# Three-pass branch and GLU products, output matrices on VectorE, one-hot products in two parts

### What is the reference?

```python
def hybrid_mixer(h, ...):
    z = h @ w_in
    q, k, v, xr, gr, u, gates = jnp.split(z, cuts, axis=-1)
    o_attn = window_attention(q, k, v, attn_sink)
    xc = centred_dwconv(xr, conv_w, conv_b)
    o_lru = gelu(gr) * (rg_lru_dir(xc, ..., False) + rg_lru_dir(xc, ..., True))
    hr, hi = s5_dir(u, ..., False) + s5_dir(u, ..., True)
    y = hr @ c_re - hi @ c_im + d_skip * u
    zg = gelu(y) @ w_glu + b_glu                      # (512, 512) @ (512, 1024)
    o_ssm = zg[..., :512] * sigmoid(zg[..., 512:])
    g = sigmoid(gates.reshape(b, l, 3, 1024))
    proj = einsum('blkw,kwd->blkd', [o_attn, o_lru, o_ssm], w_branch)   # w_branch (3, 512, 1024)
    return sum(proj * g, axis=2) @ w_out

x = x + hybrid_mixer(rms_norm(x, norm1_g), ...)
x = x + hier_moe(rms_norm(x, norm2_g), ...)           # 16 experts, 2 of 4 in the chosen group per token
out = rms_norm(x, final_norm_g)
```

### What was edited?

The branch and GLU products become three float32r passes: their weight slabs join the ring of split slabs, and the attention, recurrence, GELU and GLU outputs are split into a high part (ScalarE, for attention VectorE) and a low part (VectorE). The output matrices of the first tile, and half of those of the other three, are computed on VectorE; the backward states are turned later. The low halves of the copies into the state-space matrices are issued by SyncE in place of ScalarE. Weights of the output product are loaded in one go during the GLU, and those of the first two experts only after the last output product. The one-hot products of the first three token tiles come before the ranks of the last tile.

```diff
...
 SSM_STEPS = {
-    (0, 0): [("R", 0)], (0, 2): [("K", 0)], (0, 3): [("M", 0)], (0, 4): [("K", 1), ("Y", 0)], (0, 5): [("Z", 0), ("M", 1)],
-    (0, 6): [("Y", 1)], (0, 7): [("K", 2), ("Z", 1)],
-    (2, 0): [("M", 2)], (2, 2): [("K", 3), ("Y", 2)], (2, 3): [("Z", 2), ("M", 3)],
-    (2, 5): [("Y", 3)], (2, 6): [("Z", 3)],
+    (0, 2): [("K", 0)], (0, 3): [("M", 0), ("R", 0), ("O", 1)], (0, 4): [("K", 1), ("Y", 0)], (0, 5): [("Z", 0), ("M", 1)],
+    (0, 6): [("O", 2), ("Y", 1)], (0, 7): [("K", 2), ("Z", 1)],
+    (2, 0): [("O", 3), ("M", 2)], (2, 1): [("E", 0)], (2, 2): [("K", 3), ("Y", 2), ("E", 1)], (2, 3): [("Z", 2), ("M", 3)],
+    (2, 4): [("E", 2)], (2, 5): [("Y", 3)], (2, 6): [("Z", 3), ("E", 3)],
 }
...
-    order = [arg for step, arg in EARLY if step == "P"]
-    order += [("g", 1, d) for d in range(1, KT)]
-    return order + [("g", b, d) for b in (0, 2) for d in range(KT)]
+    order = [arg for step, arg in EARLY if step == "P"] + [("g", 1, 1)]
+    for n in range(KT // 2):
+        order += [("p", 1, n)] + [("g", 1, d) for d in (2 * n + 2, 2 * n + 3) if d < KT]
+    for n in range(KT // 2):
+        order += [("g", 0, 2 * n), ("g", 0, 2 * n + 1), ("p", 0, n)]
+    order += [("g", 2, d) for d in range(KT)]
+    return order + [("z", n) for n in range(CT)] + [("p", 2, n) for n in range(KT // 2)]
...
         ossm = U[:, :].rearrange("p (c t) -> p c t", c=CT)
-        branch_in = (oatt, olru, ossm)
+        wout = r1[:, 0:WL * HS].rearrange("p (n w) -> p n w", n=WL)
+        oatth = xch = xhi
+        oattl, olrul = [act_r[:, i * 2048:(i + 1) * 2048].rearrange("p (c t) -> p c t", c=CT) for i in range(2)]
+        xcl = olruh = xc_r[:, :].rearrange("p (c t) -> p c t", c=CT)
+        ossmh = late_r[:, :].rearrange("p (c t) -> p c t", c=CT)
+        ossml = U_r[:, :].rearrange("p (c t) -> p c t", c=CT)
+        branch_in = [(oatth, oattl), (olruh, olrul), (ossmh, ossml)]
         uT = oatt
...
+        def output_factors(d, ct):
+            cols = slice(d * GP + 4 * ct, d * GP + 4 * ct + 4)
+            def power_up(r):
+                rows = pw[:, r, 0:L + 1, cols] if d == 0 else pw[:, r, L::-1, cols]
+                return bc(rows.rearrange("p j g -> p g j"), 3, C)
+            def c_of(r):
+                return bc(cc[:, r, 4 * ct:4 * ct + 4, :], 2, L + 1)
+            return power_up, c_of
         def wn_halves(ct):
...
                         ssm_matrices(ct)
-                if key[0] == "g" and key[1] != 2 and key[2] % 2 == 0:
-                    load_plain((4 if key[1] == 0 else 0) + key[2] // 2)
-            for n in range(len(last_slabs)):
-                if n < WL:
-                    if n == 0:
-                        sp.wait_ge(full["big"], BIG.index(("p", 0, KT - 1)) + 1)
-                    if n == WP:
-                        sp.wait_ge(full["big"], BIG.index(("g", 2, KT - 1)) + 1)
-                else:
-                    sp.wait_ge(full["big"], slab_last_job(last_slabs[n - WL][0]) + 1)
-                load_slab(last_slabs, n, WL, wlate, last_in)
-                if n == WL - 1:
+                if key in (("z", 1), ("z", 2), ("z", 3), ("p", 2, 0)):
+                    if key == ("z", 1):
+                        sp.wait_ge(full["tp"], TP.index(("y3", CT - 1)) + 1)
+                    n = 2 * (m - ORDER.index(("z", 1)))
+                    for i in range(n, n + 2):
+                        load_slab(last_slabs, i, WL, wout, last_in)
+                if key == ("p", 2, 1):
+                    sp.wait_ge(full["big"], BIG.index(("g", 2, KT - 1)) + 1)
                     for t in range(NT):
...
-            sp.wait_ge(full["tp"], TP.index(("y3", CT - 1)) + 1)
             for h in range(2):
-                expert_w13(h, h)
                 expert_w2(h, h)
...
                 if t == NT - 1:
-                    sp.wait_ge(x1_sq, 2 * NT)
-                    expert_w13(3, 3)
+                    sp.wait_ge(full["big"], BIG.index(("wo", NT - 1, 1)) + 1)
+                    expert_w13(0, 0)
+                    expert_w13(1, 1)
                 sp.wait_ge(h2_ready, t + 1)
...
             expert_w13(2, 2)
+            sp.wait_ge(x1_sq, 2 * NT)
+            expert_w13(3, 3)
             sp.wait_ge(w13_lo, KC)
...
             pool.wait_ge(full["big"], BIG.index(("pv", KT - 1)) + 1)
-            for ct in range(CT):
+            for ct in range(1, CT):
                 b = ct % 2
...
                 tv = [t.rearrange("p (g j c) -> p g j c", g=4, j=L + 1) for t in (tmpC, tmpD)]
-                for d in range(2):
-                    cols = slice(d * GP + 4 * ct, d * GP + 4 * ct + 4)
-                    def power_up(r):
-                        rows = pw[:, r, 0:L + 1, cols] if d == 0 else pw[:, r, L::-1, cols]
-                        return bc(rows.rearrange("p j g -> p g j"), 3, C)
-                    def c_of(r):
-                        return bc(cc[:, r, 4 * ct:4 * ct + 4, :], 2, L + 1)
-                    link(nc.gpsimd.tensor_tensor(tv[0], power_up(0), c_of(0), MUL))
-                    link(nc.gpsimd.tensor_tensor(tv[1], power_up(1), c_of(1), MUL))
-                    link(nc.gpsimd.tensor_tensor(cp[:, b, 2 * d].rearrange("p g m -> p (g m)"), tmpC, tmpD, SUB))
-                    link(nc.gpsimd.tensor_tensor(tv[0], power_up(0), c_of(1), MUL))
-                    link(nc.gpsimd.tensor_tensor(tv[1], power_up(1), c_of(0), MUL))
-                    link(nc.gpsimd.tensor_tensor(tmpC, tmpC, tmpD, ADD))
-                    nc.gpsimd.tensor_scalar(cp[:, b, 2 * d + 1].rearrange("p g m -> p (g m)"), tmpC, -1.0, None,
-                                            MUL).then_inc(cp_ready, 1)
-                    pool.wait_ge(cp_ready, 2 * ct + d + 1)
+                power_up, c_of = output_factors(0, ct)
+                link(nc.gpsimd.tensor_tensor(tv[0], power_up(0), c_of(0), MUL))
+                link(nc.gpsimd.tensor_tensor(tv[1], power_up(1), c_of(1), MUL))
+                link(nc.gpsimd.tensor_tensor(cp[:, b, 0].rearrange("p g m -> p (g m)"), tmpC, tmpD, SUB))
+                link(nc.gpsimd.tensor_tensor(tv[0], power_up(0), c_of(1), MUL))
+                link(nc.gpsimd.tensor_tensor(tv[1], power_up(1), c_of(0), MUL))
+                link(nc.gpsimd.tensor_tensor(tmpC, tmpC, tmpD, ADD))
+                nc.gpsimd.tensor_scalar(cp[:, b, 1].rearrange("p g m -> p (g m)"), tmpC, -1.0, None,
+                                        MUL).then_inc(cp_ready, 1)
+                pool.wait_ge(cp_ready, ct)
...
-            def plain_weights(key):
-                slabs, slots, ring, done = ((last_slabs, WL, wlate, last_in) if key[0] != "p" or key[1] == 2 else
-                                            (plain_slabs, WP, wplain, plain_in))
-                n = index_of(slabs, key)
-                pe.wait_ge(done[n % slots], slab_count(slabs, n, slots))
-                return ring[:, n % slots, :]
+            def out_weights(n, h):
+                i = index_of(last_slabs, ("wo", h, n))
+                pe.wait_ge(last_in[i], 16)
+                return wout[:, i, :].rearrange("p (k c) -> p k c", k=2)
...
                 pe.wait_ge(*lo_done(m))
-                return [w[:, m % 2, :].rearrange("p (k c) -> p k c", k=KT) for w in (wh, wl)]
-            def channels(key, w, rhs, ks):
+                return [w[:, m % 2, :] for w in (wh, wl)]
+            def channels(key, w, rhs, ks, before_k=lambda k: None):
...
                 for k in range(ks):
-                    ins = mmul(bank[:, :], w[:, k, :], rhs[:, k, :], start=(k == 0), stop=(k == ks - 1))
+                    before_k(k)
+                    mmul(bank[:, :], w[0][:, k, :], rhs[0][:, k, :], start=(k == 0), stop=False)
+                    mmul(bank[:, :], w[0][:, k, :], rhs[1][:, k, :], start=False, stop=False)
+                    ins = mmul(bank[:, :], w[1][:, k, :], rhs[0][:, k, :], start=False, stop=(k == ks - 1))
                 ins.then_inc(full["big"], 1)
...
-                w = split_weights(key)
-                bank = pe_bank(pe, "big", key)
-                for k in range(KT):
+                w = [a.rearrange("p (k c) -> p k c", k=KT) for a in split_weights(key)]
+                def turned(k):
                     if key == ORDER[0]:
                         pe.wait_ge(*emptied("big", ("x", k)))
-                    mmul(bank[:, :], w[0][:, k, :], hnh[:, k, :], start=(k == 0), stop=False)
-                    mmul(bank[:, :], w[0][:, k, :], hnl[:, k, :], start=False, stop=False)
-                    ins = mmul(bank[:, :], w[1][:, k, :], hnh[:, k, :], start=False, stop=(k == KT - 1))
-                ins.then_inc(full["big"], 1)
+                channels(key, w, (hnh, hnl), KT, turned)
             def branch(b, d):
-                w = plain_weights(("p", b, d // 2)).rearrange("p (k c) -> p k c", k=CT)
-                channels(("p", b, d), w[:, :, (d % 2) * P:(d % 2 + 1) * P], branch_in[b], CT)
+                w = [a.rearrange("p (k c) -> p k c", k=CT)[:, :, (d % 2) * P:(d % 2 + 1) * P]
```

(173 more changed lines are left out.)

26 lines of the change are left out of this document (15 added, 11 removed).

### What does the profiler show before the change?

The page is one execution under the profiler, slowest core; times in us unless marked ns, Lnnn a source line. Parts: engine busy times, 40 slices in busy tenths (PEclk is TensorE's granted clock), DMA queues, the critical chain, the costliest instruction groups (busy, mean ns, idle before and its releaser), DMA issues.

```text
span 805.7 us, 10103 instructions
## 1 busy us (share of the span) xinstructions
PE 706.4 (88%) x3458; PEld 476.7 (59%) x3458; DVE 420.0 (52%) x718; ACT 331.3 (41%) x496; POOL 335.0 (42%) x443
## 2 busy tenths in 40 slices
PE   1988899988999999699989999999956999999940
PEld 1865667676656656466767744355555677776620
DVE  2797746694555444362352012311475777777617
ACT  6426668644455531013224310021225566666503
POOL 2482936344777778978840200000051333333000
PEclk9998999999999999899999999999969999999985
DMA  7330231223022033142045391470049899999436
GB/s 230 95 95 28 78 79 28 53 66 93 27 78 79 1 78 83 49 105 78 28 105 131 82 313 57 146 271 27 26 132 290 268 348 338 343 340 333 154 127 257
DMA packets 113824, 111.54 MB, mean 138 GB/s; under 512 B 15707, under 2 KB 101879, under 8 KB 113720
## 3 DMA queue, kind: packets, MB, share of 16 engines
q1 hardware_dynamic: 104384, 99.10, 39.3%
q0 software_dynamic: 6288, 10.31, 4.0%
q10 hardware_dynamic: 3112, 1.61, 0.8%
HBM read 104.49 MB, written 12.66 MB: 145 GB/s over the span
## 4 chain that ended last, share of the span: by engine, by line
PE 64%; POOL 10%; issue 9%; DVE 9%; ACT 4%; POOLq 1%; DMA 1%; ACTq 1%; SPq 0%; DVEq 0%
PE big L834 9%; PE big L1086 7%; PE big L1162 7%; PE big L844 6%; PE big L845 6%; PE big L846 6%; PE tp L814 4%; PE sc L1139 4%; PE sc L1141 4%; PE sc L1140 4%; POOL X L703 3%; POOL X L699 3%; PE big L1021 2%; PE big L904 2%; PE tp L1117 1%
## 5 line engine op out<-in xcount | busy, mean ns | idle before, releaser
L844 PE MATMUL big<-hnh,wh 128*128 128x512 f32 x336 | 138.7, 413 | 5.2 <-DVE wl L469 5.2
L845 PE MATMUL big<-hnl,wh 128*128 128x512 f32 x336 | 133.1, 396 | 0.0
L846 PE MATMUL big<-hnh,wl 128*128 128x512 f32 x336 | 132.9, 395 | 0.0
L844 PEld LDWEIGHTS big<-hnh,wh 128*128 128x128 f32 x336 | 64.6, 192 | 27.7 <-issue 8.0
L469 DVE TENSOR_TENSOR wl<-wraw,wh 128x1024 fp32r<-128x1024 f32 x36 | 53.9, 1503 | 43.8 <-ACT wh L1240 42.6
L845 PEld LDWEIGHTS big<-hnl,wh 128*128 128x128 f32 x336 | 64.7, 193 | 13.5 <-issue 1.0
L846 PEld LDWEIGHTS big<-hnh,wl 128*128 128x128 f32 x336 | 64.3, 191 | 14.2
L1086 PE MATMUL big<-wlate,mix 128*128 128x512 f32 x128 | 57.8, 597 | 1.8 <-DVE mix L1732 1.5
L1162 PE MATMUL big<-r,late 128*128 128x512 f32 x128 | 57.8, 594 | 1.5 <-DVE late L1948 1.3
L834 PE MATMUL big<-act,wplain 128*128 128x512 f32 x128 | 57.6, 593 | 0.0
L1139 PE MATMUL sc<-w13h,xgTh 128*128 128x512 f32 x128 | 52.1, 407 | 6.0 <-DVE xgTl L1977 3.5
(11 more groups left out here) (300 smaller groups left out, 1345.8 us busy)
## 6 DMA issues: line engine op xcount, KB each, us to landing
r<-in_moe_w SPq DMA_DIRECT2D x32, 1024.0 KB, 11.7
wraw<-in_w_in SPq DMA_DIRECT2D x38, 512.0 KB, 4.0
act<-in_moe_w SPq DMA_DIRECT2D x8, 1024.0 KB, 11.5
h<-in_moe_w SPq DMA_DIRECT2D x8, 1024.0 KB, 11.5
wlate<-in_w_out SPq DMA_DIRECT2D x8, 512.0 KB, 4.0
r<-in_x SPq DMA_DIRECT2D x4, 512.0 KB, 6.2
wraw<-in_w_in SPq DMA_DIRECT2D x8, 256.0 KB, 3.6
wplain<-in_w_branch SPq DMA_DIRECT2D x4, 512.0 KB, 4.4
```

Of the source, the lines that this page charges most:

```text
L844: mmul(bank[:, :], w[0][:, k, :], hnh[:, k, :], start=(k == 0), stop=False)
L845: mmul(bank[:, :], w[0][:, k, :], hnl[:, k, :], start=False, stop=False)
L846: ins = mmul(bank[:, :], w[1][:, k, :], hnh[:, k, :], start=False, stop=(k == KT - 1))
```

### How fast was the old version?

| What | Value |
|---|---|
| Time, median of 3 runs | 810.77 us |
| Profiled execution: time, span | 807.39 us, 805.7 us |
| TensorE busy | 706.4 us (88%) |
| VectorE busy | 420.0 us (52%) |
| ScalarE busy | 331.3 us (41%) |
| GpSimd busy | 335.0 us (42%) |
| Mean granted clock of TensorE | 0.959 |
| High part of a slab (ScalarE, L1240), mean | 1049 ns |
| Low part of a slab (VectorE, L469), mean | 1503 ns |
| Chain that ended last: TensorE, GpSimd, VectorE | 64%, 10%, 9% |

### What was predicted before the run?

TensorE was taken to bound the kernel between 190 and 530 us, waiting only some 16 us. The terms 23 + 8.7 - 3 - 1.5 - 1 gave 26 us saved, so 785 us, range 777 to 796.

### Did it help?

Change in run time: -1.3%.

The changed kernel takes 801.09 us (median of 4 runs, 795.67 to 801.96) against 810.99 us before (4 runs): a ratio of 0.9872, 95% interval 0.9843 to 0.9901. It is faster by 9.9 us where 26 us were forecast. The profiled execution took 800.98 us; its span of 799.3 us is 6.4 us under that of the profile before.

What follows compares the result with a forecast made beforehand.

Steps and rivals of the forecast that it cites:

- The shorter products: Branch and GLU products: three f32r passes take 0.70 us against 0.88 us, saving 0.18 us on each of 128, about 23 us.
- The 1.5 us counted there for waits on the added parts: Last GLU tile: its two parts ahead of branch 2 were to cost 1.5 us more.
- a few late splits should cost 3 us: Weight slabs: sixteen more are split on ScalarE and VectorE behind 5.6 us of passes; a few late ones cost 3 us.
- The ten microseconds of the block: First tile's output matrices on VectorE: twelve operations near 0.7 us each, starting when attention ends, estimated at 10 us.
- The case against a faster kernel: Attention and branches: two-slab ring starves, some 24 slabs wait 1.5 us each, with late expert weights 814 us; slower: 0.04.
- The wait for the matrices: First tile: TensorE's 7.2 us wait for GpSimd's output matrices goes, and about 1.5 us of slow passes after it.
- the 8.7 us counted for the first tile: Gain in the sum from the 7.2 us wait for output matrices and about 1.5 us of slow passes after it.
- ends at 313 us: GpSimd's state scan: ends at 313 us and is now needed only around 330.
- Late expert loads, counted at 1 us: Expert weights: later loads of the first experts cost 1 us.
- The one-hot products, counted at nothing: Routing: 9.68 us of products start early, but last tile's ranks queue behind 7.3 us and VectorE has 8 us left; nothing counted.

### Why was the prediction wrong in size?

It named the right direction (faster) and the right bound, TensorE's own queue between 190 and 530 us (its waits there, read as some 16 us, add up to 17.0 us), and missed the size: 785 us forecast, range 777 to 796, 801.09 us measured.

**The shorter products were right, and close in sum partly by luck.** The forecast took 0.18 us off each of 128 products. In branch 0 a product in three passes takes 0.68 us where a plain one took 0.88 us. In the GLU and branch 2, which hold 64 of the 128, it takes 0.70 us where it took 0.86 us: TensorE's busy time there fell from 55.4 to 45.0 us, by 10.4 us and not 11.5. The 1.5 us counted there for waits on the added parts did not come either, since the two waits of 0.39 and 0.92 us stand where the kernel before had one of 0.90 us. The stage shrank from 57.8 to 47.5 us. Attention with 32 products shrank by 4.7 us, where 5.8 us were forecast.

**The main cause: VectorE's block of matrix operations stood in front of a low part that TensorE needed next.** The step that failed is the term "a few late splits should cost 3 us". It measured 12.3 us: TensorE stopped twice for low parts of weight slabs, which VectorE had not yet subtracted, 4.16 and 2.72 us, and ran slowly behind these stops, 2.5 and 2.95 us more. The ten microseconds of the block were estimated well (303.10 to 313.02 us, though twelve operations at the 0.7 us named would make 8.4 us); its price was not. The ring holds two slabs, 11 us of passes, and when the block began TensorE was already 4 us into the first. The case against a faster kernel named this very thing and was kept out of the sum. (Its own price, 24 slabs at 1.5 us, is 36 us, which with the rest of the sum gives some 818 us and not the 814 us stated.)

That it is the order is shown by a kernel with the same operations in another order (one low part between the two halves of the first block, the second tile's matrices ahead of a gating that waits for TensorE): both stops on low parts are gone, and it takes 790.92 us, a ratio to before of 0.9764 where the change has 0.9872, some 8.8 us. With VectorE's matrices left out the time is 787.97 us (0.9732), close to the forecast, and one stop of 1.32 us on a low part is left; so the sixteen more slabs in the ring cost little by themselves.

The second stop seems to follow from the first. TensorE reached the first tile's lag kernels (the small products that use its output matrices) 138.5 us after the scan's first input, against 130.4 us in the reordered kernel, and so VectorE's copies and low parts behind them fell beside GpSimd's own matrix operations: two copies of 0.73 us took 2.56 us there, and 0.65 us in the reordered kernel, where they ran ahead of GpSimd's operations. No run tries this alone.

**The wait for the matrices went for the first tile, and another came for the second, which the sum put at nothing.** The stop of 7.2 us is gone, with 2.2 us of slow work behind it (1.5 us were counted). In its place TensorE waits 4.00 us for the second tile's matrices, and 2.3 us are lost behind that. VectorE's half stands behind a low part and a gating which themselves wait for TensorE: with zeros in place of the matrices the stop is still 4.79 us, and with the half moved ahead of the gating it is 5.08 us, for GpSimd's half. No run here removes it. The move still pays: with all matrices back on GpSimd the three-pass kernel takes 808.6 us, with one stop of 22.39 us.

These terms (12.3 us instead of 3, 6.3 us that were not counted, 0.7 us more than the 8.7 us counted for the first tile, and a stop of 2.17 us on a low part, at 407 us in the kernel before, that is gone) make about 12.8 of the 13.1 us by which the stage of branch 0 and the state-space steps fell short: 11.5 us faster was forecast, 1.6 us slower measured.

**The scan "ends at 313 us" was carried over from before and failed.** It ended at 327.8 us. Counted from its first input, the scan took 125.6 us before and 138.3 us after. With all matrices back on GpSimd, and with VectorE's matrices left out, it took 134.1 us. So some 4 us belong to VectorE's matrix block, and 8.5 us to the rest of the change; VectorE's added splits are the likely part of that, but no run has them alone. A step of the scan of 0.36 us takes up to 0.88 us beside the block. The Trainium skill, "SBUF — State Buffer", section "SBUF: two separate sides", says that VectorE with two SBUF inputs and GpSimd reading SBUF exclude each other for a whole instruction, whichever starts first. The trace fits that: a step grows by about 0.5 us, less than one VectorE operation of 0.80 us. In the reordered kernel the late scan and this slowing left the stop of 5.08 us.

**Late expert loads, counted at 1 us, cost more in the loop; in the time the difference is not clear.** The output groups of the loop took 152.2 us instead of 147.9 us, with 3.5 us of waits for weights. The late loads alone, put into the kernel before, gave 151.5 us and a ratio of 1.0026 (1.0007 to 1.0046), some 2 us, with 1 us inside the interval. Loading the fourth expert early in the changed kernel gave 149.7 us and 797.54 us, a ratio of 0.9833 (0.9793 to 0.9874) that is not clear of the change's 0.9872 (0.9843 to 0.9901).

**The one-hot products, counted at nothing, came to nothing.** The first expert starts 89.4 us after the start of the output products instead of 91.1 us, but then takes 21.4 us instead of 18.7 us to its first output group. The profile shows a lower clock there: in these two stretches, of the kernel before and the kernel after (start and end, length, busy time of each engine, granted clock, share and rate of transfers):

```profile
608.70:618.00 9.30, 7.04 (x34) 5.55 (x34) 5.26 (x6) 6.78 (x8) 2.52 (x4) 1.00 1.05 342
```

```profile
595.50:605.00 9.50, 8.47 (x32) 6.70 (x32) 4.10 (x4) 5.31 (x6) 2.22 (x4) 0.79 0.75 231
```

Before, TensorE was busy with the one-hot products (9.66 us in the 13 us ahead of the expert); after, it had 4.28 us of work in the 12.5 us ahead of it, and the granted clock was 0.79 over the first 9.5 us of the expert against 1.00. No run has the one-hot products alone in either order, so neither the 1.8 us nor the 2.7 us is shown to be theirs, and that the clock is the whole of the 2.7 us was not tried.

What stays open: the 1.9 us that the profile after is later before any changed product runs. Kernels with the same code up to there reach that point between 184.7 and 189.6 us, so it changes from one execution to the next, and the totals of two traces can differ by this much without a cause in the change.

### What carries over to other kernels?

When a bound engine gets faster, read the queues of the engines that feed it: not whether they have room on average (VectorE was busy for 58% of the span) but what stands in front of the next operand at the moment it is due. A long block in such a queue belongs behind or between the items a ring needs; here a kernel with the first block cut in two by a low part, and the second moved forward, was about 8.8 us faster. A stop is to be priced with the slow passes behind it, here 2.3 to 2.95 us for stops of 2.7 to 4.2 us and nothing for stops of 1.3 and 2.2 us, and an end time read from the old trace holds only while the engines beside it keep their load.

### What was not expected of the hardware?

VectorE and GpSimd slow each other in both directions. A step of GpSimd's scan took up to 0.88 us instead of 0.36 us beside VectorE's matrices. A 128x576 operation of VectorE took 0.75 us with GpSimd idle; in the reordered kernel, beside GpSimd's own matrix operations, the same one took up to 1.86 us:

```profile
329.16 1.86 DVE L1834 TENSOR_TENSOR act<-pw,cc 128x576 f32<-128x576 f32 x1
330.95 1.78 DVE L1835 TENSOR_TENSOR act<-pw,cc 128x576 f32<-128x576 f32 x1
```

After a stop of only 2.72 us TensorE went on at the lower of its two clocks: the granted clock was 0.50 for the next 6.1 us (1.2 of 2.4 GHz), the three passes of a product took 1.28 us there, and 0.68 us afterwards at 1.00. After a stop of 2.17 us in the kernel before, and one of 1.32 us in the kernel with VectorE's matrices left out, the granted clock stayed at 1.00.
